# Routed experts: order of the weight loads, and another way to build the scatter matrix

**Trace summary.** The page is one execution under the profiler, slowest core; times in us unless marked ns, Lnnn a source line. Parts: engine busy times, 40 slices in busy tenths (PEclk is TensorE's granted clock), DMA queues, the critical chain, the costliest instruction groups (busy, mean ns, idle before and its releaser), DMA issues.

```text
span 1692.8 us, 24977 instructions
## 1 busy us (share of the span) xinstructions
PE 1528.6 (90%) x10000; PEld 1025.6 (61%) x10005; DVE 595.2 (35%) x1322; ACT 381.7 (23%) x801; POOL 103.9 (6%) x124
## 2 busy tenths in 40 slices
PE   6998999998996999997899999999789499989978
PEld 4554777775664877775678888788664443323323
DVE  2233322222333332232376566765640511111131
ACT  2222222222222222212222333223310111101110
POOL 1000000000000000000201221122100000000000
PEclk9999999999997999997899999999989699999989
DMA  8352444435404344435221122202202568998840
GB/s 235 100 148 87 147 157 158 156 127 136 109 29 149 125 149 149 149 99 174 75 76 27 51 76 76 76 7 95 101 2 100 225 248 346 377 362 355 351 171 25
DMA packets 149194, 245.63 MB, mean 145 GB/s; under 512 B 17066, under 2 KB 124194, under 8 KB 136818
## 3 DMA queue, kind: packets, MB, share of 16 engines
q1 hardware_dynamic: 147696, 241.78, 41.3%
q0 software_dynamic: 720, 2.28, 0.5%
q10 hardware_dynamic: 690, 0.28, 0.1%
HBM read 243.21 MB, written 1.11 MB: 144 GB/s over the span
## 4 chain that ended last, share of the span: by engine, by line
PE 79%; DMA 6%; DVE 6%; ACT 4%; issue 2%; SPq 1%; POOL 1%; ACTq 0%; POOLq 0%; DVEq 0%
PE wb L879 18%; PE acc L898 9%; PE wb L972 7%; DMA W<-in_experts_gate_up_dram 5%; PE wb L777 5%; PE wb L1231 4%; PE wb L977 4%; PE acc L855 3%; PE acc L1173 3%; PE acc L1073 2%; PE acc L1256 2%; PE wb L1270 2%; PE acc L1078 2%; PE acc L1065 2%; PE acc L1339 2%
## 5 line engine op out<-in xcount | busy, mean ns | idle before, releaser
L879 PE MATMUL wb<-hT,W 128*128 128x256 f32 x1408 | 308.0, 379 | 0.6 <-DVE hT L1737 0.6
L879 PEld LDWEIGHTS wb<-hT,W 128*128 128x128 f32 x1408 | 267.4, 190 | 45.1 <-issue 9.6
L898 PE MATMUL acc<-W,work 128*128 128x512 f32 x352 | 154.8, 592 | 2.1 <-DVE work L1825 2.1
L1231 PE MATMUL wb<-W,work 128*64 128x512 f32 x512 | 114.6, 600 | 18.6 <-DMA W<-in_experts_gate_up_dram 18.6
L972 PE MATMUL wb<-hT,W 128*128 128x256 f32 x512 | 122.5, 393 | 0.0
L898 PEld LDWEIGHTS acc<-W,work 128*128 128x128 f32 x352 | 66.7, 190 | 78.4 <-issue 77.3
L972 PEld LDWEIGHTS wb<-hT,W 128*128 128x128 f32 x512 | 97.5, 196 | 14.1
L1445 ACT ACTIVATE work<-work,cols 128x256 f32<-128x256 f32 x88 | 48.0, 592 | 218.3 <-DVE work L1805 218.2
L1231 PEld LDWEIGHTS wb<-W,work 128*64 128x64 f32 x512 | 39.9, 138 | 91.3 <-issue 91.2
L1805 DVE TENSOR_TENSOR work<-wb,work 128x512 f32<-128x512 f32 x44 | 30.4, 692 | 166.0 <-PE wb L879 155.8
L777 PE MATMUL wb<-W,hT 128*128 128x384 f32 x256 | 87.7, 492 | 1.1 <-DMA W<-in_w_qkv_a_dram 1.1
(11 more groups left out here) (333 smaller groups left out, 1932.4 us busy)
## 6 DMA issues: line engine op xcount, KB each, us to landing
W<-in_experts_gate_up_dram SPq DMA_DIRECT2D x64, 1024.0 KB, 11.6
W<-in_w_up_dram SPq DMA_DIRECT2D x44, 1024.0 KB, 7.8
W<-in_w_down_dram SPq DMA_DIRECT2D x22, 1024.0 KB, 5.1
W<-in_gdn_w_in_dram SPq DMA_DIRECT2D x16, 1024.0 KB, 9.4
wide<-in_experts_down_dram SPq DMA_DIRECT2D x16, 1024.0 KB, 6.8
work<-in_experts_down_dram SPq DMA_DIRECT2D x16, 1024.0 KB, 7.1
W<-in_w_qkv_a_dram SPq DMA_DIRECT2D x24, 512.0 KB, 6.7
W<-in_gdn_w_in_dram SPq DMA_DIRECT2D x16, 512.0 KB, 5.2
```

The lines of the kernel that those rows point to most:

```text
L879: ins = pe.matmul(wb[:, bank, half * T:(half + 1) * T], w[:, kt, f * P:(f + 1) * P], hT[:, kt, :], start=kt == 0, stop=kt == KT - 1)
L898: ins = pe.matmul(all_acc[2 * t + n], aT[:, s, f, t * P:(t + 1) * P], w_down(s)[:, f, n * 512:(n + 1) * 512], start=False, stop=False, ski ...
L1231: ins = pe.matmul(wb[x * CAP:(x + 1) * CAP, s, :].rearrange("p (h c) -> p h c", h=2), xg[:, s, k, x * CAP:(x + 1) * CAP], w_both(s, x)[:, ...
```

**Starting point.**

- time, median of 3 runs: 1696.82 us (1695.87 to 1698.32)
- profiled execution, its own time: 1694.57 us
- its span in the trace: 1692.8 us
- mean granted TensorE clock: 0.959 of full speed
- PE busy: 1528.6 us, 90% of the span
- VectorE, ScalarE busy: 595.2 us, 381.7 us
- DMA, mean over the span: 145 GB/s, 245.63 MB

**Reference program.**

```python
def _hier_moe(x, w_group, b_group, w_router, b_router, w_gate, w_up, w_down):
    ...
    comb = (g_onehot[:, :, None] * within[:, None, :]).astype(x.dtype)   # token x group x expert
    out = jnp.zeros_like(xt)
    for grp in range(MOE_GROUPS):
        h = (jax.nn.silu(jnp.einsum("td,edf->tef", xt, w_gate[grp]))
             * jnp.einsum("td,edf->tef", xt, w_up[grp]))
        out = out + jnp.einsum("tef,efd->td", h * comb[:, grp, :, None], w_down[grp])
    return out.reshape(bsz, seq, d)
```

**Modification.** The down weights are no longer between two loads of up weights in the way they were: the queue gets the up weights of pair i+3 once `up(i+1)` is done, and then the down weights of pair i+2 once `down(i)` is done. `spread` is gone. VectorE makes the scatter matrix with tokens on partitions (`weigh`, two operations of 128x256, from the places and the combination weights that are already there in that layout), TensorE transposes its two 128x128 blocks in `turn`, behind the two of the activations, into the rest of the same PSUM bank, and one copy of ScalarE (128x512 where it was 128x256) brings both to SBUF. In the router the two transposes of the places and one VectorE operation are left out. `aR` now has two buffers.

```diff
-            def routed_later(j, s, _more):
-                sp.wait_ge(r_up, j + 1)
-                rfront(j + 2, s)
-                sp.wait_ge(r_down, 2 * j + 2)
-                rdown(j + 2, s)
+            def routed_later(i, s, _more):
+                sp.wait_ge(r_up, i + 2)
+                rfront(i + 3, 1 - s)
+                sp.wait_ge(r_down, 2 * i + 2)
+                rdown(i + 2, s)
...
-                in_pairs(sp, PAIRS - 2, routed_later)
+                sp.wait_ge(r_up, 1)
+                rfront(2, 0)
+                in_pairs(sp, PAIRS - 3, routed_later)
+                sp.wait_ge(r_down, 2 * (PAIRS - 2))
+                rdown(PAIRS - 1, 1)
                 sp.wait_ge(r_up, PAIRS - 1)
...
-                pe.wait_ge(rt_dve, RT_PLACES)
-                for t in range(TT):
-                    ins = pe.transpose(acc[0:EXPERTS, 1, T + t * P:T + (t + 1) * P], place[:, t, :], ident)
-                ins.then_inc(rt_pe, 1)
...
                 def turn(j):
                     s = j % 2
                     pe.wait_ge(r_act, j + 1)
+                    pe.wait_ge(r_weighed, 2 * j + 2)
                     for f in range(2):
-                        ins = pe.transpose(wb[:, s, f * P:(f + 1) * P], aS[:, s, f * P:(f + 1) * P], ident)
+                        pe.transpose(wb[:, s, f * P:(f + 1) * P], aS[:, s, f * P:(f + 1) * P], ident)
+                    for t in range(TT):
+                        ins = pe.transpose(wb[:, s, (2 + t) * P:(3 + t) * P],
+                                           weighed[:, s, t].rearrange("p x c -> p (x c)"), ident)
                     ins.then_inc(r_turned, 1)
 
-                def spread(j):
-
-                    for x in range(2):
-                        ins = pe.matmul(wb[x * CAP:(x + 1) * CAP, 3, :],
-                                        ident[0:EXPERTS, 2 * j + x:2 * j + x + 1].to_broadcast([EXPERTS, CAP]),
-                                        combT[:].rearrange("p a b -> p (a b)"), start=True, stop=True)
-                    ins.then_inc(r_rows, 1)
-
                 def scatter(j):
-                    pe.wait_ge(r_selout, 2 * j + 2)
+                    pe.wait_ge(r_aR, j + 1)
...
                     for h in range(2):
-                        if h:
-                            pe.wait_ge(r_selout, 2 * j + 2)
                         for f in range(2):
...
-                    if j:
-                        pe.wait_ge(r_yd, j)
-                    spread(j)
                     if j:
                         scatter(j - 1)
                     down(j)
...
-                        act.activation(aR.rearrange("p f c -> p (f c)"), wb[:, j % 2, 0:2 * P], ACT.Copy)\
-                            .then_inc(r_aR, 1)
+                        act.activation(turned[:, j % 2, :], wb[:, j % 2, :], ACT.Copy).then_inc(r_aR, 1)
...
+                def weigh(j):
+
+                    if j > 1:
+                        dve.wait_ge(r_turned, j - 1)
+                    dve.tensor_tensor(weighed[:, j % 2], bcast(bcast(const("slots")[:, 0:CAP], 1, 2), 1, TT),
+                                      bcast(place[:, :, 2 * j:2 * j + 2], 3, CAP), ALU.is_equal)\
+                        .then_inc(r_weighed, 1)
+                    dve.wait_ge(r_weighed, 2 * j + 1)
+                    dve.tensor_tensor(weighed[:, j % 2], weighed[:, j % 2],
+                                      bcast(comb[:].rearrange("p t g e -> p t (g e)")[:, :, 2 * j:2 * j + 2], 3, CAP),
+                                      ALU.mult).then_inc(r_weighed, 1)
...
                     for j in range(PAIRS):
-                        s = j % 2
                         if j == 1:
                             gathered(3)
-                        dve.wait_ge(r_rows, j + 1)
-                        dve.tensor_scalar(sel_out[:, s, :], wb[:, 3, T:2 * T], const("place_col"), None,
-                                          ALU.is_equal).then_inc(r_selout, 1)
-                        dve.wait_ge(r_selout, 2 * j + 1)
-                        dve.tensor_tensor(sel_out[:, s, :], sel_out[:, s, :], wb[:, 3, 0:T], ALU.mult)\
-                            .then_inc(r_selout, 1)
                         if j + 1 < PAIRS:
                             gated(j + 1)
                         if j + 2 < PAIRS:
                             window(j + 2)
+                            weigh(j + 2)
                         dve.wait_ge(r_down, 2 * j + 2)
                         dve.tensor_copy(yR[:, 512:1024], wb[:, 3, :]).then_inc(r_yd, 1)
```

More of the change, by code:

```diff
@@ L244, in build @@
         aS = work.take(2, HID)
-        aR = work.take(2, 2 * CAP)
+        turned = work.take(2, 4 * P)
+        aR = [turned[:, s, 0:2 * P].rearrange("p (f c) -> p f c", f=2) for s in range(2)]
+        sel_out = [turned[:, s, 2 * P:4 * P] for s in range(2)]
         yR = work.take(D)
-        sel_out = work.take(2, T)
+        weighed = work.take(2, TT, 2, CAP)
         wd_odd = work.take(2, 2, D)
@@ L320, in build @@
         most_i = sb("most_i", [P, 1], I32)
-        combT = sb("combT", [EXPERTS, 2, T])
+        combT = sb("combT", [EXPERTS, T])
         pt_in = sb("pt_in", [P, TT, 2 * P])
@@ L451, in build @@
         rt_pe, rt_dve, rt_act = sem("router_tensor"), sem("router_vector"), sem("router_scalar")
-        RT_LOGITS, RT_COUNTED, RT_TRANSPOSED = 1, 2, 3
+        RT_LOGITS, RT_COUNTED = 1, 2
         RT_GROUP_SHIFTED, RT_PAIR_DIFFERENCE, RT_COMB, RT_CHOSEN, RT_PLACES = 1, 2, 3, 4, 5
@@ L455, in build @@
         s_most, s_combT, s_comb_out = (sem(f"router_{n}") for n in ("most_ready", "combT_ready", "comb_stored"))
-        (r_sel, r_gath, r_xa, r_xd, r_wa, r_wd, r_up, r_silu, r_act, r_turned, r_aR, r_down, r_rows, r_selout,
+        (r_sel, r_gath, r_xa, r_xd, r_wa, r_wd, r_up, r_silu, r_act, r_turned, r_aR, r_down, r_weighed,
          r_scat, r_ya, r_yd) = (
@@ L459, in build @@
                                          "window_ready_act", "window_ready_dve", "up", "silu",
-                                         "act", "act_transposed", "aR_ready", "down", "rows_spread", "sel_out_ready",
+                                         "act", "act_transposed", "turned_ready", "down", "weighed_ready",
                                          "scattered",
@@ L662, in _ @@
             sp.wait_ge(s_combT, 1)
-            sp.dma_start(comb_dram, combT[:]).then_inc(s_comb_out, 16)
+            sp.dma_start(comb_dram[:, 0, :], combT[:]).then_inc(s_comb_out, 16)
             sp.wait_ge(s_comb_out, 16)
             ln_vectors(1, 6)
-            def routed_later(j, s, _more):
-                sp.wait_ge(r_up, j + 1)
-                rfront(j + 2, s)
-                sp.wait_ge(r_down, 2 * j + 2)
-                rdown(j + 2, s)
+            def routed_later(i, s, _more):
[3 more added lines that the diff above has]
+                rdown(i + 2, s)
             def mlater(i, s, _more):
@@ L1255, in scatter @@
                         for t in range(TT):
-                            ins = pe.matmul(all_acc[2 * t + h], sel_out[:, j % 2, t * P:(t + 1) * P],
+                            ins = pe.matmul(all_acc[2 * t + h], sel_out[j % 2][:, t * P:(t + 1) * P],
                                             yR[:, h * 512:(h + 1) * 512],
@@ L1270, in down @@
                                 ins = pe.matmul(wb[x * CAP:(x + 1) * CAP, 2 + h, :],
-                                                aR[:, f, x * CAP:(x + 1) * CAP],
+                                                aR[s][:, f, x * CAP:(x + 1) * CAP],
                                                 w_down_of(s)[:, x, f, h * 512:(h + 1) * 512],
@@ L1606, in experts @@
                 act.activation(rA[:, 9, :], rA[:, 8, :], ACT.Exp).then_inc(rt_act, 1)
-                act.wait_ge(rt_pe, RT_TRANSPOSED)
-                act.activation(combT[:], acc[0:EXPERTS, 1, :].rearrange("p (a b) -> p a b", a=2), ACT.Copy)\
+                act.wait_ge(rt_pe, RT_COUNTED)
+                act.activation(combT[:], acc[0:EXPERTS, 1, 0:T], ACT.Copy)\
                     .then_inc(s_combT, 1)
@@ L2113, in route @@
                 link(dve.tensor_tensor(pair_at[:, 2, :], pair_at[:, 1, :], pair_at[:, 0, :], ALU.subtract))
-                link(dve.tensor_tensor(place[:], acc[:, 2, 0:TT * EXPERTS].rearrange("p (t e) -> p t e", t=TT),
-                                       chosen[:], ALU.mult))
-                dve.tensor_scalar(place[:], place[:], -1.0, None, ALU.add).then_inc(rt_dve, 1)
+                dve.tensor_tensor(place[:], acc[:, 2, 0:TT * EXPERTS].rearrange("p (t e) -> p t e", t=TT),
+                                  chosen[:], ALU.mult).then_inc(rt_dve, 1)
                 dve.wait_ge(rt_dve, RT_PLACES)
@@ L2155, in routed @@
                     window(1)
+                    weigh(0)
                     gated(0)
                     gathered(2)
+                    weigh(1)
                     for j in range(PAIRS):
-                        s = j % 2
                         if j == 1:
                             gathered(3)
```

(6 more changed lines are left out.)

**Effect.** The edit saved 2.2% of the run time.

| | before | changed |
|---|---|---|
| time, median | 1697.57 us (1695.87 to 1701.22) | 1660.61 us (1658.99 to 1663.44) |
| ratio | | 0.9782 (95%: 0.9764 to 0.9799) |
| span of the profiled execution | 1692.8 us | 1657.8 us |
| the pairs' stage: start of the first up product to the first VectorE work on the sums | 278.44 us | 241.47 us |

What follows compares the result with a forecast made beforehand. TensorE was to set the round: twelve rounds from 17.3 to 15.05 us save 27 us, the end rounds about 2, so 29 us off 1696.8 gives about 1668 us, 8 times in 10 between 1663 and 1677.

Steps and rivals of the forecast that it cites:

- The main cause: Expert rounds: up weights issued only after a down product hold up TensorE every second round; rounds average 17.4 us, 15.68 without wait.
- the size of TensorE's round: Expert rounds after the change: 15.68 without a load wait, minus 1.00 spread, plus 0.37 for two transposes, is 15.05 us.
- The ends of the stage: Rounds at the two ends of the expert rounds, which did not wait: 0.6 us less each, about 2 us together.
- The step on the load queue: Expert rounds: loads need 15.5 us a pair, but a lead of about 10 us lasts 12 rounds, so TensorE sets the round.
- The way to the other side: Expert rounds: down weights behind 4 MB of up weights land late for every down product; rounds 17.5 us, total 1700 us.

**Why the prediction had the direction right and the size wrong.**

**The main cause.** A round is TensorE's work for one pair: the up product (gate and up weights), the transposes, before the change the spread, the scatter and the down product. The kernel went from 1697.57 to 1660.61 us, 37 us less, in the main because TensorE no longer waited for up weights. It had waited in nine of twelve rounds, six times for 2.2 to 4.8 us, because the issue of the up weights stood behind that of down weights which themselves waited for a down product; the new order ended that wait. With the new order alone the kernel took 1677.29 us where the kernel before took 1699.57 on the same chip, 22 of the 37 us. With the old order and half of the up-weight bytes left out it took 1677.8, and the stage of the pairs, from the first up product to the first VectorE work on the token sums, was as long to 0.01 us (256.33 and 256.34). The prediction named this cause.

**What the new scatter matrix adds.** It shortens TensorE's round from 15.45 to 14.47 us, but only once no load holds the round. Alone, with the old order, it gave nothing: 1700.22 us against 1699.57. The traces, one execution of each, show two losses. The round that is done earlier waits longer for the same weights, 28.0 us in sum where it was 18.6; and those waits of 3.6 to 5.1 us were each followed by an up product at a lower granted clock (means of 0.70 to 0.83), 8.5 to 10.1 us long where 6.87 is its length without a wait. On top of the new order it is worth 14.9 us in the stage (256.34 to 241.47). The two parts alone give 22 and 0, together 37.

**The step that failed: the size of TensorE's round.** The prediction took 15.68 us for a round that waits for no load, took off 1.00 for the spread, added 0.37 for two more transposes, and came to 15.05. Measured is 14.47. All but 0.02 of the 0.58 us come from three readings:

- The round that was taken as free of waits began with an up product right after a wait, 7.09 us; one that follows a down product without a wait takes 6.87, with the new order alone and in the changed kernel. That is 0.22.
- Taking out the spread gave more than its own 1.00 us, as the scatter, which was put at no change, became shorter. Behind the spread it took 3.63 us, and behind the transposes it takes 3.44. In the changed kernel the one scatter that comes straight after a down product still takes 3.65. That is 0.19.
- The two new transposes take 0.22 us behind the two of the activations, not 0.37 again. That is 0.15.

The Trainium skill, TensorEngine Tiling (Array Packing), section Key Properties, says that a change of the tiling mode drains TensorE. The trace agrees as far as it goes: the spread works in tiles of 32 x 64, and the transposes ahead of the scatter have its own 128 x 128; in the kernel before the weight loads idle 0.81 us at the step from spread to scatter, and that gap is not there at the step from transposes to scatter. No run changed the tile shape alone, so the cause of the 0.19 us is not shown.

Over twelve rounds the 0.58 us make 7 us. The rounds measured 207.5 and then 173.7 us, 33.8 less, where 27 was forecast. The ends of the stage gave 0.7 and 2.5 us, together 3.2 where about 2 was forecast: at the last pair the chain of waits no longer holds 0.70 us of VectorE's copy and a spread of 1.07. 33.8 + 3.2 = 37.0.

**The step on the load queue held, in part by luck.** It was that the queue, at 15.5 us a pair, would be a little slower than TensorE, but that a lead of some 10 us would last twelve rounds. Measured: 420 GB/s in the rounds, or 6.29 MB in 15.0 us, against a round of 14.47. The time between the landing of a pair's last up weights and their use went from 8.8 us (pair 5, counted from 0) to 1.5 us (pair 15, the last). Both rates were faster than forecast, by about half a microsecond a pair, so their difference stayed. By an estimate, a queue at the forecast 15.5 us beside rounds of 14.47 would have fallen behind by 1.0 us a round, 10 us from pair 5 to pair 15, more than the 8.8 that were there. That the queue did not hold the rounds is shown by the changed kernel with half of the up-weight bytes left out, which has rounds of 14.47 us too.

**The way to the other side did not come.** It was that down weights, now behind 4 MB of up weights, would be late. They took longer to land (median 11.9 to 13.2 us in the rounds, where it was 6.8 to 6.9), but no down product waited for them: those of the last pair but one, issued at 1559.7 us at the latest, had landed by 1577.3 and were used at 1584.67.

**What to carry to other kernels.**

In a queue that is issued in program order, put the load whose buffer comes free first ahead of one that must wait, even if the other is used sooner; look for an issue that waits on work which the next issue doesn't need. Here that alone gave 22 of 1700 us. A saving on an engine that waits for data in the same loop can be worth nothing until the wait is gone, as 1700.22 against 1699.57 us was here, so measure the parts in that order. Take the length of a round from one with no wait at either end. When the wait is gone, compare landing times with the times of use: here 1.5 us are left at the sixteenth pair, so a further cut of TensorE's round by more than an estimated 0.1 us (1.5 us over twelve rounds) would need fewer bytes as well.

**What the runs showed of the hardware.**

- The granted clock was lower behind the longer waits. In the kernel before, up products behind eight waits of 0.25 to 2.88 us ran at 1.00, and the one behind a wait of 4.77 us at a mean of 0.82, 8.58 us long. With the scatter matrix alone changed, six products behind waits of 3.62 to 5.05 us ran at means of 0.70 to 0.83 and took 8.54 to 10.08 us. These means lie between the two levels of 1.2 and 2.4 GHz. In the changed kernel the clock stayed at 1.00 through 194 us of rounds with TensorE busy all of the time and the load queue full.
- An up product behind a wait was longer at the full clock too: 7.09 us behind waits as short as 0.25 us, where 6.87 is its length behind a down product. Why is not shown.
- A full load queue cost TensorE nothing here: rounds of 14.47 us at 289 and at 415 GB/s.
- The queue kept up 415 GB/s for 160 us, and 420 over 40 us of it. The Trainium skill, HBM Reference, section Specifications (TRN2), says that a core that streams alone measures about 425 GB/s, above its share of some 358 when both cores of a pair stream; the trace agrees with the first, and no run here shows the second.
